# Attention of a hybrid two-layer block: a loop of four rounds, and the same rounds written out and overlapped

## Chip, cores and metric

The program runs on one core of a Trainium2 chip. The metric is the device time of one execution, in microseconds (us): 2309.73 as the median of three runs before the change (2309.22 to 2310.43). Every time below is in us unless it is marked ns.

## What is computed

Two token groups, 128 context tokens (`x_prompt`) and 128 latent tokens (`x_sample`), go through two layers with the same weights. What matters here is the token mixer of a layer: one input projection feeds a windowed attention with a sink (branch A) and a gated delta rule (branch B); their outputs are gated by sigmoids of two more slices of the projection.

```python
def token_mixers(h, P, l, latent):
    q_a, k_a, v_a, qkv_b, z_b, b_b, a_b, gt_a, gt_b = jnp.split(h @ P['w_in'][l], offsets, axis=-1)
    ...
    if latent is None:
        o_a = context_attention(q_a, k_a, v_a, sink)
    else:
        o_a = latent_attention(axial_rope(q_a, rope), axial_rope(k_a, rope), v_a, ctx_k, ctx_v, sink)
    o_b, s_fin = bidir_delta(q_b, k_b, v_b, g_b, beta_b, s0)
    o_b = rmsnorm(o_b, P['dn_norm_g'][l]) * jax.nn.silu(z_b.astype(F32).reshape(B, T, DN_HEADS, DN_DV))
    br_a = o_a.reshape(B, T, Q_W) @ P['w_pa'][l]
    br_b = o_b.reshape(B, T, DN_VW) @ P['w_pb'][l]
    y = (jax.nn.sigmoid(gt_a) * br_a + jax.nn.sigmoid(gt_b) * br_b) @ P['w_o'][l]

def softmax_with_sink(q, k, v, mask, sink):
    s = jnp.einsum('bqhgd,bkhd->bhgqk', qg, k).astype(F32) * (d ** -0.5)
    s = jnp.where(mask, s, NEG_INF)
    p = jax.nn.softmax(jnp.concatenate([s, sk], axis=-1), axis=-1)[..., :-1]
    return jnp.einsum('bhgqk,bkhd->bqhgd', p.astype(v.dtype), v)
```

There are 8 query heads and 2 key heads of 128 channels. A context query sees 128 keys, a latent query 256 (128 cached context keys and the 128 latent ones). After the mixer comes a dense SwiGLU (layer 0) or a router with eight experts of which each token takes two (layer 1).

## The kernel before

The program is written engine by engine: a block of code for SyncE (weights in), GpSimdE, ScalarE, TensorE and VectorE each, all in program order, with semaphores between them. A table `Steps` gives every step of an engine a name and a number; `X.at("name", l, i)` is the semaphore value after which that step of layer `l` and loop turn `i` is done. So the order of the work is the order of the code on each engine, and a wait holds everything behind it on its engine. The index `g` is the token group (0 context, 1 latent) and `ps` the PSUM tensor with its eight banks of 128x512 floats.

A layer runs through these stages. The adaLN rows and the norm. The input projection, 30 weight units of 1 MB: ScalarE copies each unit to a rounded high part (line 436), VectorE subtracts to the low part (441), TensorE multiplies with both (1085, 1088). ScalarE brings the results out of PSUM into `tok`, nine copies `t0` to `t8` (826, 827), of which `t5` to `t8` are the two gate slices. The delta rule: eight heads in four pairs `i`; each pair has six levels `v`, and in each level TensorE does `left` for both heads `s` (1289), ScalarE copies the result out (`evac_t`, 865), TensorE does `right` (1297, 1299) and, in most levels, one unit of adaLN rows for later (`other_rows`, 1103), and VectorE masks the result for the next level (`masked`, 1812). Between these stand the steps that prepare the next pair; the last pair has no next one. After the levels come `values`, `outputs`, the final states (1308 to 1320) and VectorE's sums (1833 to 1840, 1895).

Then attention, a loop of four turns on four engines (GpSimdE 722, ScalarE 927, TensorE 1376, VectorE 1911). Turn `i` handles query heads `i` and `i + 4`, one for each key head `s`, for both groups:

- GpSimdE copies the queries next to each other (`q`, 727); TensorE turns them (`qt`); ScalarE copies them out, scaled (`qe`, 931).
- TensorE multiplies with the keys (`sc`, 1385, 1386).
- VectorE takes the maximum of each row (`mx`, 1916), the maximum with the sink (`mm`, 1920), its negative (`nm`, 1923) and the sink's difference (`sd`, 1927).
- ScalarE takes the exponentials with their sums (`P`, 936) and the sink's (`se`, 941).
- TensorE turns the weights (`pt`), ScalarE copies them out (`pe`, 945), TensorE multiplies with the values (`pv`, 1397 to 1399); VectorE adds and inverts the sums (`dn`, `rc`, 1930, 1933) and scales the result into `tok` (`o`, 1938).

One turn uses one buffer for each of these. TensorE's next `qt` stands behind the `pv` of the turn ahead. Before its loop VectorE waits for the adaLN rows and works them in (`first_rows`, 1617 and 1621, in layer 0; the copy of line 1904 in layer 1; three gain steps, 1909, in both), and GpSimdE takes a power for the delta rule's norm (720). After its loop ScalarE takes the sigmoid of both gate slices in place (949) and waits for VectorE to scale the delta rule's output (`y`, 1945); TensorE turns both branches (line 1067, the helper of all transposes) and the output projections follow, 12 units a layer.

## Time and profile before

| | |
|---|---|
| median of three runs | 2309.73 (2309.22 to 2310.43) |
| profiled execution, its own time | 2314.62 |
| its span, first to last instruction | 2312.8 |
| mean granted TensorE clock | 0.960 |
| busy: TensorE, VectorE, ScalarE, GpSimdE | 91%, 69%, 52%, 8% |

All durations come from the profiled execution, so sums are made against 2314.62, which is 4.89 above the median. The span is 1.8 shorter than that execution's own time. The engines are named PE (TensorE), PEld (its weight loads), DVE (VectorE), ACT (ScalarE), POOL (GpSimdE) and SP (SyncE, which issues the weight transfers). Matmul ends are modelled, and a 128-column fp32 product shows as two records.

### The profile page before, as it was taken

The numbers are of one execution on the slowest core, as the hardware profiler recorded it, in microseconds if no ns is written. First come the engines' busy times: TensorE is split into PE (matmuls) and PEld (weight loads), VectorE is DVE, ScalarE is ACT, GpSimd is POOL, SyncE is SP. The second block draws the span as 40 slices with busy tenths as digits, with TensorE's granted clock in tenths as the row PEclk, the third lists the DMA queues.
The fourth block names the chain that finished last, engine by engine and source line by source line (L and its number), as shares of the span: only waits on it lengthen the run. The fifth ranks groups of instructions, "written<-read, shape, count | busy, mean of one in ns | idle before, by whom it ended". The sixth has DMA issues, their size and how long they took to land.

```text
span 2312.8 us, 30843 instructions
## 1 busy us (share of the span) xinstructions
PE 2115.5 (91%) x11648; PEld 1773.7 (77%) x11648; DVE 1596.0 (69%) x1668; ACT 1204.0 (52%) x1308; POOL 183.2 (8%) x225
## 2 busy tenths in 40 slices
PE   5999898798998999899596999999999999999993
PEld 2988676577997898787475788888788878888882
DVE  3677355555444777454554889888898979888983
ACT  2543333533334544333532677777677767777771
POOL 2020232001000021222100000000000000000000
PEclk9999999798999999999797999999999999999996
DMA  7545355153554454434051999999999999999990
GB/s 278 183 164 182 126 173 192 45 172 107 190 174 145 147 174 155 138 120 154 9 194 61 331 358 363 351 364 361 336 353 351 361 338 352 358 366 355 361 341 21
DMA packets 254542, 537.87 MB, mean 233 GB/s; under 512 B 9540, under 2 KB 56708, under 8 KB 252356
## 3 DMA queue, kind: packets, MB, share of 16 engines
q1 hardware_dynamic: 250596, 526.11, 64.5%
q0 software_dynamic: 3808, 9.80, 1.3%
q8 instruction: 100, 1.64, 0.3%
q14 instruction: 38, 0.31, 0.0%
HBM read 532.21 MB, written 3.67 MB: 232 GB/s over the span
## 4 chain that ended last, share of the span: by engine, by line
PE 45%; issue 6%; DVE 1%; ACT 1%; POOL 0%; DVEq 0%; POOLq 0%; ACTq 0%
PE ps L1085 27%; PE ps L1088 13%; PE ps L1067 1%; PE ps L1503 1%; PE ps L1515 1%; PE ps L1289 0%; PE ps L1297 0%; PE ps L1299 0%; PE ps L1103 0%; ACT wsp L436 0%; PE ps L1097 0%; DVE tok L2094 0%; DVE hreg L1592 0%; DVE qreg L1607 0%; DVE hreg L1595 0%
## 5 line engine op out<-in xcount | busy, mean ns | idle before, releaser
L441 DVE TENSOR_TENSOR wsp<-ring,wsp 128x2048 fp32r<-128x2048 f32 x341 | 776.8, 2289 | 174.8 <-ACT wsp L436 173.5
L436 ACT ACTIVATE wsp<-ring 128x2048 fp32r<-128x2048 f32 x341 | 650.3, 1915 | 263.1 <-PE ps L1088 262.5
L1085 PE MATMUL ps<-wsp,hT 128*128 128x512 f32 (+1 forms) x3328 | 745.9, 372 | 28.4 <-ACT wsp L436 10.5
L1085 PEld LDWEIGHTS ps<-wsp,hT 128*128 128x128 f32 x3328 | 580.7, 191 | 134.3 <-issue 10.7
L1088 PE MATMUL ps<-wsp,hT 128*128 128x512 f32 (+1 forms) x1664 | 388.7, 367 | 0.1
L1088 PEld LDWEIGHTS ps<-wsp,hT 128*128 128x128 f32 x1664 | 290.1, 189 | 52.3 <-DVE wsp L441 0.5
L1085 PE MATMUL ps<-wsp,fT 128*128 128x512 f32 x1072 | 264.9, 391 | 4.0 <-ACT wsp L436 2.6
L441 DVE TENSOR_TENSOR wsp<-qreg,wsp 128x2048 fp32r<-128x2048 f32 x112 | 252.2, 2288 | 12.5 <-ACT wsp L436 11.8
L1085 PEld LDWEIGHTS ps<-wsp,fT 128*128 128x128 f32 x1072 | 201.5, 189 | 45.9 <-issue 2.8
L436 ACT ACTIVATE wsp<-qreg 128x2048 fp32r<-128x2048 f32 x112 | 212.8, 1916 | 10.8 <-PE ps L1088 10.8
L1812 DVE TENSOR_TENSOR dnx<-ps,dnx 128x512 f32<-128x512 f32 x96 | 66.2, 690 | 109.8 <-PE ps L1299 109.3
L1088 PE MATMUL ps<-wsp,fT 128*128 128x512 f32 x536 | 141.5, 389 | 0.0
L1158 PE MATMUL ps<-hT,wsp 128*128 128x256 f32 x1152 | 140.4, 284 | 0.1
L1158 PEld LDWEIGHTS ps<-hT,wsp 128*128 128x128 f32 x1152 | 138.9, 192 | 1.4 <-issue 1.4
L630 POOL TENSOR_TENSOR small<-small 128x2 f32<-128x2 f32 x8 | 5.6, 705 | 1477.6 <-DVE small L1574 1477.6
L1088 PEld LDWEIGHTS ps<-wsp,fT 128*128 128x128 f32 x536 | 100.6, 188 | 20.9
L865 ACT ACTIVATE dnx<-ps 128x256 f32<-128x256 f32 x96 | 36.7, 383 | 136.2 <-PE ps L1289 135.6
L1705 DVE SCALAR_TENSOR_TENSOR hreg<-qreg,small,hreg 128x256 f32<-128x256 f32 x192 | 89.0, 534 | 0.0
L688 POOL TENSOR_TENSOR dnx<-dnx 128x256 f32<-128x256 f32 x96 | 71.2, 767 | 172.8 <-DVE dnx L1792 123.4
L1289 PEld LDWEIGHTS ps<-dnx 128*128 128x128 f32 x384 | 47.1, 191 | 39.7 <-DVE dnx L1812 31.7
L1043 ACT ACTIVATE fT<-ps 128x512 fp32r<-128x512 f32 x56 | 33.6, 599 | 76.0 <-PE ps L1067 76.0
L1299 PE MATMUL ps<-dnx 128*128 128x128 f32 x384 | 70.7, 275 | 0.1
(289 smaller groups left out, 1984.2 us busy)
## 6 DMA issues: line engine op xcount, KB each, us to landing
ring<-in_w_e_up SPq DMA_DIRECT2D x112, 1024.0 KB, 7.6
qreg<-in_w_e_gate SPq DMA_DIRECT2D x110, 1024.0 KB, 6.8
ring<-in_w_e_down SPq DMA_DIRECT2D x110, 1024.0 KB, 6.9
ring<-in_w_in SPq DMA_DIRECT2D x60, 1024.0 KB, 5.3
ring<-in_w_ada SPq DMA_DIRECT2D x48, 1024.0 KB, 5.4
ring<-in_w_ff_gate SPq DMA_DIRECT2D x11, 1024.0 KB, 5.3
ring<-in_w_ff_up SPq DMA_DIRECT2D x11, 1024.0 KB, 5.3
ring<-in_w_ff_down SPq DMA_DIRECT2D x11, 1024.0 KB, 5.6
```

The source lines that it names most:

```text
L436: act.activation(part(u, 0), unit(u), ACT.Copy).then_inc(unit_hi, 1)
L441: dve.tensor_tensor(part(u, 1), unit(u), part(u, 0).bitcast(F32), ALU.subtract).then_inc(unit_lo, 1)
L688: dg.inc(pool.tensor_tensor(AM[s][v % 3], AA[2 * (i % 2) + s], lev[:, v * P:(v + 1) * P].rearrange("p (o k) -> p o k", o=1) .to_broadcast( ...
L865: odn.inc(AC(TM[s], ps[:, 2 * s, 0:256].rearrange("p (g k) -> p g k", g=G), ACT.Copy), "T%d_%d" % (v, s))
L1043: omo.inc(AC(fT[:, b, 0].rearrange("p a b -> p (a b)"), ps[:, 2 + b, :], ACT.Copy), "he%d" % j)
L1085: mm(o, (hi, lo)[x], part(u, 0)[:, c:c + wide], start=(first and x == 0), stop=False)
L1088: ins = mm(o, hi, part(u, 1)[:, c:c + wide], start=False, stop=last)
L1158: ins = mm(ps[:, 2 + n % 6, 256 * c:256 * c + 256], part(up + n, y)[:, k * 256 + c * P:k * 256 + (c + 1) * P], hT[:, x, k, :], start=(k + ...
L1289: ins = mm(ps[:, 2 * s, g * P:(g + 1) * P], AM[s][v % 3][:, g], EE[s][:, 0, g], start=True, stop=True)
L1299: ins = mm(ps[:, b, (2 + g) * P:(3 + g) * P], TM[s][:, g], EE[s][:, 1, g], start=False, stop=True, skip_group_check=True)
L1705: ocv.inc(STT(acc[s], x, w, acc[s], ALU.mult, ALU.add), "t%d%d" % (j, s))
L1812: odn.inc(TT(EE[s].rearrange("p d g k -> p (d g) k"), ps[:, 2 * s + 1, :].rearrange("p (a k) -> p a k", k=P), lev[:, (LEVELS + v - 1) * P: ...
```

## The change

1. The loops of the attention are written out in Python, and each engine's steps of neighbouring rounds are laid into each other: TensorE does the scores of round `i + 1` ahead of the weights' transposes of round `i`, and the product with the values one round later. Queries `qT`, weights `pr` and `prT`, the small columns `am` and the scores' banks are there twice, by `i % 2`.
2. Both key heads `s` share one instruction where they had two: one copy of the queries out of PSUM, one pair of maxima for the rows of both heads, one of each small step, and one multiplication for the result.
3. GpSimdE's copies of the queries are gone; TensorE turns them straight from `tok`.
4. The first round's queries, scores, maxima and exponentials, and the second round's queries, stand inside the last pair of the delta rule: TensorE's at the levels 1, 3 and 4, ScalarE's at 2, 5 and 6, VectorE's at 4.
5. VectorE's adaLN rows and gain steps stand between the rounds instead of ahead of them.
6. The gate slices `t7` and `t8` get their sigmoid at the copy out of PSUM, `t5` and `t6` in place right behind the copies of the keys, ahead of the delta rule. The sigmoid behind the attention is gone.

Loads of ScalarE's function table: the one ahead of the sigmoid stands ahead of `t7` now. In layer 1 the router's exponential (line 1015 before) has none of its own any more, since the attention's exponential is the last function with a table ahead of it.

TensorE, layer 0, the last pair's third level; `left` is the first row, `right` are the rows that alternate. Before:

```order
L1289 MATMUL ps<-dnx 128x128 x4
L1297 MATMUL ps<-dnx 128x128
L1299 MATMUL ps<-dnx 128x128
L1297 MATMUL ps<-dnx 128x128
L1299 MATMUL ps<-dnx 128x128
```

and now (`left` is line 1303, `right` 1311 and 1313):

```order
L1303 MATMUL ps<-dnx 128x128 x4
L1358 MATMUL ps<-hreg,dnx 128x128
L1359 MATMUL ps<-hreg,dnx 128x256
L1358 MATMUL ps<-hreg,dnx 128x128
L1359 MATMUL ps<-hreg,dnx 128x256
L1311 MATMUL ps<-dnx 128x128
L1313 MATMUL ps<-dnx 128x128
```

The scores of the first round (1358, 1359) now stand between `left` and `right` of that level.

TensorE, layer 0, from the last instruction of the delta rule on. Before, with the loop's branch and its waits:

```order
L1320 MATMUL ps<-dnx 128x256
L1376 UNCONDITIONAL_BRANCH
L1376 ISA
L1379 ISA
L1067 MATMUL ps<-con,wba 128x128 x2
```

and now (1081 is the helper of the transposes, 1384 to 1386 the product with the values):

```order
L1334 MATMUL ps<-dnx 128x256
L1358 MATMUL ps<-hreg,dnx 128x128
L1359 MATMUL ps<-hreg,dnx 128x256
L1358 MATMUL ps<-hreg,dnx 128x128
L1359 MATMUL ps<-hreg,dnx 128x256
L1081 MATMUL ps<-con,tok 128x128 x4
L1081 MATMUL ps<-con,dnx 128x128 x6
L1358 MATMUL ps<-hreg,dnx 128x128
L1359 MATMUL ps<-hreg,dnx 128x256
L1358 MATMUL ps<-hreg,dnx 128x128
L1359 MATMUL ps<-hreg,dnx 128x256
L1384 MATMUL ps<-tok,dnx 128x128
```

Where a turn began with queries that GpSimdE had copied, the scores of the second round stand first, then the third round's queries, the first round's transposes, and the third round's scores ahead of the first product with the values.

VectorE, layer 0, behind the delta rule's last small step (1895, now 1962). Before:

```order
L1895 TENSOR_SCALAR small<-small 128x16
L1617 TENSOR_TENSOR mod<-ps,mod 128x512
L1621 SCALAR_TENSOR_TENSOR mod<-mod,hreg 2x512 x2
L1909 SCALAR_TENSOR_TENSOR mod<-mod,hreg 2x1024 x3
L1911 UNCONDITIONAL_BRANCH
```

and now:

```order
L1962 TENSOR_SCALAR small<-small 128x16
L1899 TENSOR_REDUCE small<-ps 128x2 x2
L1902 TENSOR_TENSOR small<-small 128x4
L1904 TENSOR_SCALAR small<-small 128x4
L1905 TENSOR_TENSOR small<-small 128x4
L1981 TENSOR_TENSOR small<-small 128x4
L1983 RECIPROCAL small<-small 128x4
L1668 TENSOR_TENSOR mod<-ps,mod 128x512
L1672 SCALAR_TENSOR_TENSOR mod<-mod,hreg 2x512 x2
L1899 TENSOR_REDUCE small<-ps 128x2 x2
```

The second round's maxima come first, the adaLN rows (1668, 1672) between them and the third round's; a gain step follows each of the later rounds.

The diff, cut to its core:

```diff
-        at_g = steps("attn_pool", 4, both(["q%d"]))
-        at_p = steps("attn_pe", 4, both(["qt%d", "sc%d", "pt%d", "pv%d"]))
...
+        at_p = steps("attn_pe", 1, ["qt0", "sc0", "qt1"] + [x for i in range(4) for x in
+                                                           ["sc%d" % (i + 1)] * (i < 3) + ["pv%d" % (i - 1)] * (i > 0)
+                                                           + ["qt%d" % (i + 2)] * (i < 2) + ["pt%d_0" % i, "pt%d_1" % i]] + ["pv3"])
...
+        QB, SB, TB, VB = 4, ((5, 6), (0, 1)), (2, 3), 7
...
-                                   ACT.Silu if j in (3, 4) else ACT.Copy), "t%d" % j)
+                                   ACT.Silu if j in (3, 4) else ACT.Sigmoid if j > 6 else ACT.Copy), "t%d" % j)
...
+                gt = tok[:, :, T_GA:T_GB]
+                act.wait_ge(evac.sem, evac.at("t6", l))
+                onl.inc(AC(gt, gt, ACT.Sigmoid), "sig")
...
+                def queries(i):
+                    act.wait_ge(at_p.sem, at_p.at("qt%d" % i, l))
+                    if i < 2:
+                        act.wait_ge(dh_v.sem, dh_v.at("at1", l, 3))
+                    oat.inc(AC(qT[i % 2], ps[:, QB, :].rearrange("p (s g t) -> p s g t", s=2, g=G), ACT.Copy, scale=SCALE), "qe%d" % i)
+
+                def weights(i, s):
+                    act.wait_ge(at_v.sem, at_v.at("nm%d" % i, l))
+                    for g in range(G):
+                        oat.inc(AC(pr[i % 2][s][:, g:1 + 2 * g], ps[:, SB[i % 2][s], g * P:(1 + 2 * g) * P]
+                                   .rearrange("p (a b) -> p a b", b=P), ACT.Exp, bias=am[i % 2][2][:, s, g:g + 1],
+                                   accum_out=am[i % 2][3][:, s, g:g + 1]), "P%d" % i)
...
+                        elif v == 2:
+                            queries(0)
+                        elif v == 5:
+                            queries(1)
+                            weights(0, 0)
+                        elif v == 6:
+                            weights(0, 1)
...
-                with act.Fori(0, 4) as i:
+                for i in range(4):
+                    act.wait_ge(at_v.sem, at_v.at("sd%d" % i, l))
+                    oat.inc(AC(am[i % 2][5], am[i % 2][4], ACT.Exp), "se%d" % i)
+                    if i < 2:
+                        queries(i + 2)
...
-                gt = tok[:, :, T_GA:COLS]
-                act.wait_ge(evac.sem, evac.at("t8", l))
-                onl.inc(AC(gt, gt, ACT.Sigmoid), "sig")
+                        act.wait_ge(at_p.sem, at_p.at("pt%d_%d" % (i, s), l))
+                        oat.inc(AC(prT[i % 2][s], ps[:, TB[s], 0:384].rearrange("p (a b) -> p a b", a=3), ACT.Copy), "pe%d_%d" % (i, s))
+                    if i < 3:
+                        weights(i + 1, 0)
+                        weights(i + 1, 1)
...
+                def queries(i):
+                    if i:
+                        pe.wait_ge(at_a.sem, at_a.at("qe%d" % (i - 1), l))
+                    else:
+                        pe.wait_ge(dh_a.sem, dh_a.at("re1", l, 3))
+                    for s in range(2):
+                        for g in range(G):
+                            ins = tr(ps[:, QB, (2 * s + g) * P:(2 * s + g + 1) * P], tok[:, g, (i + 4 * s) * P:(i + 4 * s + 1) * P])
+                    oat.inc(ins, "qt%d" % i)
+
+                def scores(i):
+                    pe.wait_ge(at_a.sem, at_a.at("qe%d" % i, l))
+                    if i == 0:
+                        pe.wait_ge(dh_v.sem, dh_v.at("at1", l, 3))
+                    elif i == 1:
+                        pe.wait_ge(dt_v.sem, dt_v.at("oc0", l, 3))
+                        pe.wait_ge(dt_a.sem, dt_a.at("Sf0", l, 3))
+                    else:
+                        pe.wait_ge(at_a.sem, at_a.at("P%d" % (i - 2), l))
+                    for s in range(2):
+                        b = SB[i % 2][s]
+                        mm(ps[:, b, 0:P], qT[i % 2][:, s, 0], kTb[:, s, 0], start=True, stop=True)
+                        ins = mm(ps[:, b, P:3 * P], qT[i % 2][:, s, 1], kTb[:, s, 1:3].rearrange("p a b -> p (a b)"),
+                                 start=True, stop=True)
+                    oat.inc(ins, "sc%d" % i)
+
+                def weightsT(i):
+                    pe.wait_ge(at_a.sem, at_a.at("P%d" % i, l))
+                    if i == 0:
+                        pe.wait_ge(dt_v.sem, dt_v.at("oc1", l, 3))
+                        pe.wait_ge(dt_a.sem, dt_a.at("Sf1", l, 3))
+                    for s in range(2):
+                        if i:
+                            pe.wait_ge(at_a.sem, at_a.at("pe%d_%d" % (i - 1, s), l))
+                        for k in range(3):
+                            ins = tr(ps[:, TB[s], k * P:(k + 1) * P], pr[i % 2][s][:, k])
+                        oat.inc(ins, "pt%d_%d" % (i, s))
+
+                def mixed(i):
+                    pe.wait_ge(at_a.sem, at_a.at("pe%d_1" % i, l))
+                    if i:
+                        pe.wait_ge(at_v.sem, at_v.at("o%d" % (i - 1), l))
+                    else:
+                        pe.wait_ge(adb_v.sem, adb_v.at("row", l, 1))
+                        pe.wait_ge(ada_v.sem, ada_v.at("row", 1))
+                    for s in range(2):
+                        p_, c = prT[i % 2][s], 2 * P * s
+                        mm(ps[:, VB, c:c + P], p_[:, 0], tok[:, 0, T_V + s * P:T_V + (s + 1) * P], start=True, stop=True)
+                        mm(ps[:, VB, c + P:c + 2 * P], p_[:, 1], cache_v[:, s, :], start=True, stop=False)
+                        ins = mm(ps[:, VB, c + P:c + 2 * P], p_[:, 2], tok[:, 1, T_V + s * P:T_V + (s + 1) * P],
+                                 start=False, stop=True)
+                    oat.inc(ins, "pv%d" % i)
...
+                        elif v == 1:
+                            queries(0)
+                        elif v == 3:
+                            scores(0)
+                        elif v == 4:
+                            queries(1)
...
-                with pe.Fori(0, 4) as i:
...
+                for i in range(4):
+                    if i < 3:
+                        scores(i + 1)
+                    if i:
+                        mixed(i - 1)
+                    if i < 2:
+                        queries(i + 2)
+                    weightsT(i)
+                mixed(3)
...
+                def maxima(i):
+                    m, b = am[i % 2], SB[i % 2][0]
+                    dve.wait_ge(at_p.sem, at_p.at("sc%d" % i, l))
+                    if i > 1:
+                        dve.wait_ge(at_a.sem, at_a.at("P%d" % (i - 2), l))
+                    for g in range(G):
+                        oat.inc(dve.tensor_reduce(m[0][:, :, g:g + 1], ps[:, b:b + 2, g * P:(1 + 2 * g) * P], AX_X, ALU.max), "mx%d" % i)
+                    own(at_v, "mx%d" % i, l)
+                    sink = sinkb.rearrange("p (s h) -> p s h", s=2)[:, :, i:i + 1].to_broadcast([P, 2, G])
+                    oat.inc(TT(m[1], m[0], sink, ALU.max), "mm%d" % i)
+                    own(at_v, "mm%d" % i, l)
+                    oat.inc(TS(m[2], m[1], -1.0, None, ALU.mult), "nm%d" % i)
+                    oat.inc(TT(m[4], sink, m[1], ALU.subtract), "sd%d" % i)
...
+                        elif v == 4:
+                            maxima(0)
...
+                def attended(i):
+                    dve.wait_ge(at_p.sem, at_p.at("pv%d" % i, l))
+                    own(at_v, "rc%d" % i, l)
+                    o = tok[:, :, 0:D].rearrange("p g (s h k) -> p s g h k", s=2, h=4)[:, :, :, i]
+                    oat.inc(TT(o, ps[:, VB, :].rearrange("p (s g k) -> p s g k", s=2, g=G),
+                               am[i % 2][6].rearrange("p s (g o) -> p s g o", o=1).to_broadcast([P, 2, G, P]), ALU.mult), "o%d" % i)
...
-                with dve.Fori(0, 4) as i:
...
+                for i in range(4):
+                    m = am[i % 2]
+                    if i < 3:
+                        maxima(i + 1)
+                    dve.wait_ge(at_a.sem, at_a.at("se%d" % i, l))
+                    oat.inc(TT(m[5], m[5], m[3], ALU.add), "dn%d" % i)
+                    own(at_v, "dn%d" % i, l)
+                    oat.inc(dve.reciprocal(m[6], m[5]), "rc%d" % i)
+                    if i == 0:
+                        own(adb_v, "row", l, 1)
+                        dve.wait_ge(s_gain, 16 * GAIN_DMAS[l])
+                        if l == 0:
+                            wait_lo(dve, u_adb[0] + U_ADB[0] - 1)
+                            first_rows(1, ngh)
+                        else:
+                            dve.wait_ge(s_in, 16 * 3)
+                            owd.inc(CP(condW[:, :, :].rearrange("p k (o e) -> p k o e", e=NEXP),
+                                       wr[:, :, :].rearrange("p k (o e) -> p k o e", o=1).to_broadcast([P, KC, 4, NEXP])), "wr")
+                    else:
+                        attended(i - 1)
+                        gains((2, 4, 5)[i - 1])
+                attended(3)
```

## Rows read from the trace of the kernel before

**Rows 1.** Page, part 4: the chain that ended last, by line, share of the span

```profile
PE ps L1085 27%; PE ps L1088 13%; PE ps L1067 1%; PE ps L1503 1%; PE ps L1515 1%; PE ps L1289 0%; PE ps L1297 0%; PE ps L1299 0%; PE ps L1103 0%; ACT wsp L436 0%; PE ps L1097 0%; DVE tok L2094 0%; DVE hreg L1592 0%; DVE qreg L1607 0%; DVE hreg L1595 0%
```

**Rows 2.** Windows: stretch, length, busy PE, PEld, DVE, ACT, POOL, clock, DMA, GB/s

```profile
366.90:396.94 30.04, 29.10 (x220) 21.43 (x220) 10.70 (x22) 8.62 (x31) 5.75 (x9) 1.00 0.64 219
396.94:443.73 46.79, 28.64 (x121) 22.30 (x121) 23.07 (x84) 19.04 (x67) 10.74 (x13) 0.67 0.03 11
443.73:447.98 4.25, 3.93 (x32) 3.46 (x32) 3.58 (x5) 3.79 (x6) 0.00 (x0) 1.00 0.00 0
...
1102.60:1146.91 44.31, 25.17 (x121) 19.44 (x121) 21.11 (x82) 18.62 (x67) 9.26 (x13) 0.77 0.03 12
1120.27:1137.00 16.73, 10.70 (x59) 8.51 (x59) 7.73 (x36) 6.88 (x28) 2.64 (x6) 0.90 0.04 16
```

**Rows 3.** Waits from 398.5 to 443.7: sum, times, longest

```profile
ACT dnx L936 <- DVE small L1923: 12.0, 4, 3.4
```

**Rows 4.** Timeline, layer 0 (start, length, what; idle before, releaser)

```profile
399.13 0.18 DVE L1895 TENSOR_SCALAR small<-small 128x16 f32<-128x16 f32 x1 [0.99 <-ACT dnx L882]
...
399.39 2.94 POOL L720 TENSOR_TENSOR small<-small 128x16 f32<-128x16 f32 x1 [0.44 <-DVE small L1895]
...
401.46 3.89 DVE L1909 SCALAR_TENSOR_TENSOR mod<-mod,hreg 2x1024 f32<-2x1024 f32 x3
...
403.08 0.69 PE L1067 MATMUL ps<-con,wba 128*128 128x128 f32 x2 [6.14 <-POOL wba L727]
```

**Rows 5.** Groups by shape, 398.5 to 450: busy, mean ns, idle before

```profile
L945 ACT ACTIVATE dnx<-ps 128x384 f32<-128x384 f32 x8 | 3.9, 491 | 1.6 <-PE ps L1067 1.6
...
L1916 DVE TENSOR_REDUCE small<-ps 128x1 f32<-128x256 f32 x8 | 3.3, 414 | 0.0
...
L1916 DVE TENSOR_REDUCE small<-ps 128x1 f32<-128x128 f32 x8 | 2.3, 292 | 6.4 <-PE ps L1386 6.4
...
L1920 DVE TENSOR_SCALAR small<-small 128x2 f32<-128x2 f32 x8 | 1.7, 224 | 0.1
```

**Rows 6.** Timeline: exponentials of one turn, products with the values at either clock

```profile
411.64 0.79 PE L1397 MATMUL ps<-tok,dnx 128*128 128x128 f32 x2
...
413.94 0.63 PE L1399 MATMUL ps<-tok,dnx 128*128 128x128 f32 x2
...
1123.67 0.37 ACT L936 ACTIVATE dnx<-ps,small 128x128 f32<-128x128 f32 x1 [2.74 <-DVE small L1923]
...
1125.27 0.30 ACT L941 ACTIVATE small<-small 128x2 f32<-128x2 f32 x2
...
1135.37 0.48 PE L1397 MATMUL ps<-tok,dnx 128*128 128x128 f32 x2
...
1136.63 0.39 PE L1399 MATMUL ps<-tok,dnx 128*128 128x128 f32 x2
```

**Rows 7.** Timeline: one level of layer 0's last pair

```profile
376.62 0.83 ACT L865 ACTIVATE dnx<-ps 128x256 f32<-128x256 f32 x2 [3.33 <-PE ps L1289]
...
377.06 0.30 PEld L1297 LDWEIGHTS ps<-dnx 128*128 128x128 f32 x2 [0.22 <-ACT dnx L865]
...
378.26 0.69 DVE L1812 TENSOR_TENSOR dnx<-ps,dnx 128x512 f32<-128x512 f32 x1 [2.58 <-PE ps L1299]
```

**Rows 8.** Timeline: the delta rule's first states, the old sigmoid, the copies behind it

```profile
246.13 2.07 PE L1267 MATMUL ps<-dnx,qreg 128*128 128x256 f32 x4 [4.23 <-DMA dnx<-in_state]
...
441.89 3.62 ACT L949 ACTIVATE tok<-tok 128x4096 f32<-128x4096 f32 x1
...
445.98 2.06 ACT L957 ACTIVATE hT<-ps 128x512 fp32r<-128x512 f32 x4 [0.46 <-DVE tok L1945]
```

**Rows 9.** Timeline: the router's table load, layer 1

```profile
1256.66 1.28 ACT L1015 ACT_TABLE_LOAD   x1 [6.66 <-DVE tok L2045]
```

**Rows 10.** Timeline: sixteen records of the output projection, first and second unit

```profile
451.93 6.29 PE L1085 MATMUL ps<-wsp,hT 128*128 128x512 f32 x16 [3.97 <-ACT wsp L436]
...
459.87 3.79 PE L1085 MATMUL ps<-wsp,hT 128*128 128x512 f32 x16
```

122 lines of the change are left out of this document (19 added, 103 removed).

## Prediction

> **What bounds the kernel now.** I read the page's chain of waits first, by line. Two thirds of it are not in the change's reach: the products of the weight units (lines 1085 and 1088) alone hold 40% of the span [rows 1]. The attention hardly appears there as one line, because it is a chain that hops between four engines, so I read its stretch by windows. From the last matmul of the delta rule to the first transpose of the outputs it takes 46.8 us in layer 0 and 44.3 in layer 1; TensorE is busy for 28.64 and 25.17 of them, no other engine for more than 23.07, and the granted clock is 0.67 and 0.77 of full speed. The last pair of the delta rule ahead of it has TensorE busy for 29.10 of 30.04 at a clock of 1.00 [rows 2]. So no engine is the bound in the attention; the order of its steps is. The waits show it: ScalarE's exponentials wait four times for VectorE's small steps, 12.0 in all, up to 3.4 each [rows 3]. The timeline shows the entry: VectorE ends the delta rule's last step at 399.31, GpSimdE's power of 2.94 stands ahead of its copies of the queries, and TensorE starts the first turn at 403.08 after 6.14 idle [rows 4].
>
> **The attention written out.** What bounds it now has to be found among the queues of the new order. I add up two.
>
> TensorE's: per round there are 4 transposes of queries, 12 units of 128 columns and one pass for the scores, 6 transposes of weights, 12 units for the products with the values: 34 units, 136 in four rounds. Of these 20 (first scores, queries of rounds 0 and 1) move into the last pair, so 116 stay. One unit is a twelfth of a turn's twelve records: 1.65 / 12 = 0.1375 at full clock (1135.37 to 1137.02), 2.93 / 12 = 0.244 at the half clock (411.64 to 414.57) [rows 6]. That is 16.0 at full and 28.3 at half clock.
>
> VectorE's: 2.4 until it is free (399.31 against 396.94) [rows 2, 4]. A round's maxima are two reductions over two key heads each, 256 and 512 columns. The two old shapes, 128 and 256 columns, took 292 and 414 ns [rows 5], a slope of 0.95 ns a column, which gives 0.41 and 0.66; three small steps at 0.22 [rows 5] follow, 1.75 in all. The sum and the inverse are two more at 0.22: 0.45. Between them, layer 0's adaLN rows take 2.15 (399.31 to 401.46), layer 1's copy about 0.3 (my estimate from the small steps). A gain step is 3.89 / 3 = 1.3 [rows 4]; the result of a round, 512 columns out of PSUM, is one step like `masked`, 0.69 [rows 7]. Then:
> - free: 2.4;
> - maxima of round 1, its sum, the rows: 4.3 in layer 0, 2.5 in layer 1;
> - maxima of round 2, sum, result, gain: 1.75 + 0.45 + 0.69 + 1.3 = 4.2;
> - maxima of round 3, sum, result: 2.9;
> - the end, a chain that nothing shortens: round 2's products 1.65, round 3's six transposes 0.8, two copies at 0.49 [rows 5], its products 1.65, its result 0.69, a hand-over of 0.22 [rows 7]: 6.0.
>
> That is 19.8 in layer 0 and 18.0 in layer 1. Against TensorE's 16.0 at full clock VectorE's queue is the longer; against 28.3 at half clock TensorE's is. ScalarE has per round four exponentials, a small one, a copy of queries and two of weights: 1.6 (1123.67 to 1125.27) + 0.3 + 0.5 + 1.0 = 3.4 [rows 5, 6], under VectorE's 4.2.
>
> So the clock decides between 18 to 20 and 28. Before, the stretch of layer 0, which began with 6.14 of idle [rows 4], had 0.67 of it, middle turns of layer 1 (1120.27 to 1137.00) had 0.90, and the dense last pair 1.00 [rows 2]. The new order follows the dense pair directly and by the sums leaves TensorE fewer gaps than the turns did, but more than the pair. I take a point a fifth of the way from full to half: 21.5 in layer 0, 20.1 in layer 1, and keep both ends for the range.
>
> The 32 transposes of the outputs ran alone at a clock of 1.00 (443.73 to 447.98) [rows 2], which came up ahead of them. The Trainium skill ("TensorE: Matmul & The Clock Gate", Part 4: PE-mode transpose) says that transposes do not count as a busy TensorE for the clock. Here no row separates this, since products of the same turn ran just before; 10 of a round's units are transposes, so by that rule the stretch leans to the half-clock result, which is a rival below.
>
> **The steps inside the last pair.** Three levels get work between `left` and `right`: 4, 12 and 4 units, at 0.1375 0.55, 1.65 and 0.55. In that place TensorE's weight loads waited 0.22 for ScalarE's copy [rows 7], so each hides 0.22: 2.1 a layer. The lower bound is nothing (another wait of the level ends last), the upper 2.75 (no cover). As TensorE is busy for 29.10 of 30.04 there, I take 2.1. VectorE's first maxima, 1.75, fit into its idle 2.58 of a level; ScalarE's steps, a copy of 0.5 and at most a copy with two exponentials, 1.3, fit into its 3.33 [rows 7]. Where they don't, a level grows by about 1.
>
> **The sigmoids.** `t7` and `t8` take a function instead of a copy at the same place, same columns: nothing. `t5` and `t6` in place are half of the old 3.62: 1.8 a layer, on ScalarE ahead of the delta rule. There the first states wait 4.23 for a DMA of the initial state [rows 8], which hides it; without that cover it costs 1.8 a layer. What goes, the 3.62 behind the attention, gains nothing on its own: the copies behind it waited another 0.46 for VectorE's `y` [rows 8], which still has to come after the last result. With the attention shorter, `y` is what ends last at its end, as now. GpSimdE's copies go, and their time is in the stretch already; its power of 2.94 [rows 4] is wanted for `y` only, twenty us later.
>
> **The router.** The table load of 1.28 in layer 1 [rows 9] stands behind a wait for VectorE; if it ended after that wait it goes from the path whole, otherwise nothing does. I take half, 0.6.
>
> **The sum.** Layer 0: 46.8 - 21.5 - 2.1 = 23.2. Layer 1: 44.3 - 20.1 - 2.1 = 22.1. With 0.6 this is 45.9. The profiled execution before took 2314.62, so 2268.7 in its terms; it stood 4.89 above the median of 2309.73, so the median comes to 2264. With the clock full throughout it would be 24.9 + 24.2 + 0.6 = 49.7, or 2260; with nothing lost in the last pair besides, 2256. The forecast's own range is 2256 to 2270.
>
> **Rivals.**
> - *Half the clock through the whole attention.* For: the stretch before had 0.67 in layer 0, and the new order still has hand-overs. Against: it starts at 1.00 with little idle, and 1120.27 to 1137.00 in layer 1 had 0.90 although TensorE was idle for 6.03 of its 16.73 [rows 2]. TensorE's queue is then 28.3: 46.8 - 28.3 - 2.1 = 16.4, 44.3 - 28.3 - 2.1 = 13.9, with 0.6 30.9: 2279.
> - *The first round is not hidden.* If its exponentials, which share ScalarE's queue with the level's copies, end only with the pair, or the second scores wait for the banks of the outputs, each layer pays one more round of 4.2: 2264 + 8.4 = 2272. For: scores 1 wait for VectorE's sums and the state copies of the last pair. Against: the idle of 2.58 and 3.33 in each level [rows 7].
> - *The gain goes to the weight transfers.* If the output projection or the experts behind it waited for weights, an earlier start would wait there. For: little; the DMA share in the attention is 0.03 [rows 2], so nothing is fetched ahead in it. Against: the same, since the ring is full and a transfer follows TensorE's freeing of a slot, so all moves up together. The time would be the old 2310.
> - *Slower: the clock is at half when the output projection begins, and stays there.* Sixteen records took 6.29 at half and 3.79 at full clock [rows 10], 2.5 more; a unit of 24 such records pays 3.75. A layer has 12 units, so both pay 90, and 2264 + 90 = 2354. It decides from 45.9 / 3.75, so 13 units, on. For: the first unit did start at half clock. Against: the second ran at full [rows 10], as a stretch of dense products follows whatever the attention was.
>
> **How the numbers follow.** The forecast has 0.73, the half clock 0.13, the round that isn't hidden 0.10, the gain that goes to transfers 0.02, the slower one 0.02. The predicted time is 2264. The range reaches from the full clock with no loss in the pair, 2256, to the half clock, 2279. What can be told from no change is 0.2%, 4.6 us: faster 0.96, within 0.02, slower 0.02.
>
> **What would show it.** In the changed profile the stretch from the last product of the delta rule to the first transpose of the outputs should be 18 to 22 long with a clock above 0.85 and TensorE idle for less than 6 of it; at 28 and a clock near 0.5 the first rival holds. The last pair should be about 2 longer, with the added scores at the full-clock pace. The wait for the initial state should still end last ahead of the first pair; if ScalarE's copies end last there, the sigmoid in place costs up to 1.8. VectorE should be the one that TensorE and ScalarE wait for in the stretch; if VectorE waits for TensorE at full clock, my queue is the wrong one. The weight units and experts should keep their pace. The prediction is wrong if the time is over 2279, or if the stretch is as told and the total isn't.

## The result and the profile after

The changed kernel takes 2258.43 as the median of four runs (2252.01 to 2258.51), the kernel before, measured beside it, 2309.47. The ratio of the runs is 0.9763, with a 95% interval of 0.9746 to 0.978; the two medians alone would give 0.9779. On the 2309.73 that the prediction started from, the ratio makes 2255.0 (2251.1 to 2258.9). Forecast were 2264 and a range of 2256 to 2279: the direction held and so did the overlap as the source of the gain, but by the ratio the gain was some 9 larger than the forecast's 45.9 (by the medians 5), and the best estimate lies 1 under the range.

The windows of the changed kernel, with the columns of [rows 2]; the first line is layer 0's last pair of the delta rule, the second the stretch from its last product to the first transpose of the outputs, the third those transposes; then layer 1's pair and stretch:

```profile
364.10:395.16 31.06, 30.53 (x238) 23.51 (x239) 11.88 (x27) 11.19 (x40) 5.76 (x9) 1.00 0.62 212
395.16:412.52 17.36, 14.10 (x104) 12.31 (x103) 14.64 (x39) 11.21 (x47) 5.48 (x5) 1.00 0.08 31
412.52:416.76 4.24, 3.93 (x32) 3.46 (x32) 3.58 (x5) 1.99 (x5) 0.00 (x0) 1.00 0.00 0
...
1046.78:1076.37 29.59, 28.82 (x222) 23.23 (x223) 12.34 (x26) 11.10 (x40) 5.75 (x9) 1.00 0.46 152
1076.37:1092.90 16.53, 14.11 (x104) 12.42 (x103) 12.89 (x37) 11.21 (x47) 5.48 (x5) 1.00 0.08 33
```

The stretches fell from 46.79 and 44.31 to 17.36 and 16.53, at a clock of 1.00 where there were 0.67 and 0.77. TensorE's busy time for the same work, and 20 units less of it, fell from 28.64 to 14.10. The pair, cut the same way before, was this long in either layer:

```profile
367.04:396.94 29.90, 29.10 (x220) 21.40 (x220) 10.55 (x22) 8.58 (x30) 5.75 (x9) 1.00 0.64 220
...
1074.17:1102.60 28.43, 27.43 (x204) 21.16 (x204) 11.02 (x21) 8.50 (x30) 5.74 (x9) 1.00 0.47 157
```

So the steps inside it cost 1.16 a layer. The exponentials' wait of [rows 3], 12.0 in all, is down to 0.2, the last line here (the waits of the stretch of layer 0: engine, line, what is waited for: sum, times, longest):

```profile
PEld ps L1384 <- ACT dnx L899: 2.1, 2, 1.2
ACT dnx L960 <- PE ps L1081: 1.5, 2, 0.9
...
DVE tok L1968 <- PE ps L1386: 0.9, 1, 0.9
...
ACT dnx L899 <- DVE small L1904: 0.2, 1, 0.2
```

And these are all the places where TensorE is idle in the stretch of layer 0 (timeline, idle before each in brackets); they sum to 3.23 of its 17.36:

```profile
397.94 0.49 PE L1358 MATMUL ps<-hreg,dnx 128*128 128x128 f32 x2 [0.33 <-ACT dnx L894]
...
400.04 0.46 PE L1384 MATMUL ps<-tok,dnx 128*128 128x128 f32 x2 [0.52 <-DVE mod L1668]
...
407.27 0.46 PE L1384 MATMUL ps<-tok,dnx 128*128 128x128 f32 x2 [0.96 <-ACT dnx L899]
...
410.13 0.49 PE L1384 MATMUL ps<-tok,dnx 128*128 128x128 f32 x2 [0.63 <-ACT dnx L960]
...
412.52 1.97 PE L1081 MATMUL ps<-con,tok 128*128 128x128 f32 x16 [0.79 <-DVE tok L1968]
```

**Where the time went, by stages.** Between the two profiled executions (spans 2312.8 and 2256.6) lie 56.2. The two stretches give 57.2, the two pairs take 2.3, the router's stage without its table load gives 0.6. The rest cancels nearly: the experts took 975.9 in the execution before, 971.0 in the changed kernel and 969.6 to 971.0 in the runs below, none of which changes their work, so about 4.9 of that profile's length, by which it also stood above its median, is hardly the change's. On the other side the third product of the output projection (29.4 to 30.9 in layer 0, 29.3 to 30.8 in layer 1), the dense layer (209.3 to 211.0) and the router's first stage (11.2 to 12.9) became longer by 1.4 to 1.7 each, 6.3 in all. No instruction was changed there; the section on the prediction comes back to it. Some 2 more were gained in stages not listed.

### The profile page after: what moved, and what is told of

The parts are those of the page before. It is cut to its first block, busy times and chain, and to the rows that moved or that the text cites. A ratio compares the mean times of both kernels' runs of the same rounds, so it can differ in the third digit from the quotient of the medians.

```text
span 2256.6 us, 30202 instructions
## 1 busy us (share of the span) xinstructions
PE 2093.8 (93%) x11648; PEld 1762.5 (78%) x11648; DVE 1581.7 (70%) x1588; ACT 1195.3 (53%) x1291; POOL 174.3 (8%) x209
## 4 chain that ended last, share of the span: by engine, by line
PE 46%; issue 6%; DVE 1%; ACT 0%; POOL 0%; DVEq 0%; ACTq 0%; POOLq 0%
PE ps L1099 27%; PE ps L1102 14%; PE ps L1554 1%; PE ps L1081 1%; PE ps L1566 1%; PE ps L1303 0%; PE ps L1311 0%; PE ps L1313 0%; PE ps L1117 0%; ACT wsp L445 0%; PE ps L1111 0%; PE ps L1126 0%; DVE tok L2152 0%; DVE hreg L1643 0%; DVE qreg L1658 0%
## 5 line engine op out<-in xcount | busy, mean ns | idle before, releaser
L1081 PE MATMUL ps<-con,tok 128*128 128x128 f32 x420 | 60.9, 274 | 13.6 <-DVE tok L2132 5.5
```

What stands on the lines that cost most here:

```text
L1081: return pe.transpose(out, src, con[0:n, K_ID:K_ID + n])
```

## The experiments

Ratios are to the kernel before, measured beside each run, with the 95% interval in brackets. Where the ratios and the medians put two kernels at different distances, both are told. Stretches are those from the delta rule's last product to the first transpose of the outputs, layer 0 and layer 1.

### The sigmoids back behind the attention

The gate sigmoid ahead of the delta rule goes, one behind the rounds comes:

```diff
-                                   ACT.Silu if j in (3, 4) else ACT.Sigmoid if j > 6 else ACT.Copy), "t%d" % j)
+                                   ACT.Silu if j in (3, 4) else ACT.Copy), "t%d" % j)
-                gt = tok[:, :, T_GA:T_GB]
...
+                gt = tok[:, :, T_GA:COLS]
+                act.wait_ge(evac.sem, evac.at("t8", l))
+                onl.inc(AC(gt, gt, ACT.Sigmoid), "sig")
```

> The sigmoids go back to where they were: plain copies for t7 and t8, one sigmoid over both gate slices behind the attention, and with it the table loads of before. Theory A (the prediction: the old sigmoid cost nothing, ScalarE waits 4.68 us for VectorE's y there): the stretch from the delta rule to the output transposes stays at 17.4 and 16.5, ScalarE's 3.62 and a table load of 1.28 overrun the 4.68 by at most 0.3 a layer, the router's load comes back with 0 to 1.3, in all 0 to 2 us slower than the changed kernel (2258 to 2260). Theory B (moving the sigmoids is a real part of the gain, since the shorter attention no longer covers them): 3 to 4 us a layer, 2265 to 2267. Side question: the first states wait 5.57 and 4.94 for their DMA in the changed kernel, 4.23 and 3.94 before. If the early sigmoids on ScalarE are behind that, these waits fall to 4.2 and 3.9 here; if it is the transfer itself, they stay between 4 and 5.6 without order.

Measured: 0.9761 (0.9741 to 0.978), 2256.22. The stretches stay at 17.36 and 16.54. ScalarE's timeline in layer 0 and the router's in layer 1:

```profile
411.66 1.28 ACT L964 ACT_TABLE_LOAD   x1
412.95 3.63 ACT L964 ACTIVATE tok<-tok 128x4096 f32<-128x4096 f32 x1
416.48 2.04 ACT L972 ACTIVATE hT<-ps 128x512 fp32r<-128x512 f32 x4
...
1210.01 1.28 ACT L1030 ACT_TABLE_LOAD   x1 [8.18 <-DVE tok L2104]
```

The copies of the branches start 2.40 behind the end of the stretch (414.08), against 2.25 in the changed kernel: the sigmoid and its load fit into ScalarE's wait for `y` up to 0.15. Moving the sigmoids earned nothing that can be measured. The router's stage is 8.5 again and 7.8 without its load, so half of the 1.28 was on the path. The first states waited 5.25 and 5.30 for their DMA with no early sigmoid, so the early sigmoid is not behind the 5.57 and 4.94 of the changed kernel; why that transfer lands when it does stays open.

### The first round out of the last pair

```diff
-                        elif v == 1:
-                            queries(0)
-                        elif v == 3:
-                            scores(0)
-                        elif v == 4:
-                            queries(1)
...
+                queries(0)
+                scores(0)
+                queries(1)
                 for i in range(4):
                     if i < 3:
                         scores(i + 1)
```

ScalarE's and VectorE's steps of that round move in the same way.

> The first round's queries, scores, maxima and exponentials and the second round's queries stand behind the delta rule instead of inside its last pair; all else as in the changed kernel. Theory A (the pair hides a whole round): the stretch grows by the chain queries 0.6, copy 0.6, scores 1.3, maxima 1.5, exponentials 1.6 and four hand-overs of 0.2, some 6 a layer, the last pair shrinks by 1.1, so 8 to 10 us in all, 2266 to 2269. Theory B (VectorE's queue is the bound, and it begins 2.2 late anyway, so that queries and scores hide there): only the maxima, 1.5 a layer, less the 1.1, so under 2 us, 2258 to 2260. Clock: if the full clock in the stretch comes from following the dense pair without a gap, it falls below 1.00 here, with up to 5 us a layer on top.

Measured: 0.9799 (0.9782 to 0.9817), 2263.76, so 0.0036 or 8.3 more than the changed kernel by the ratios, 5.3 by the medians.

```profile
394.24:416.35 22.11, 16.63 (x121) 14.31 (x119) 16.17 (x44) 14.02 (x57) 5.48 (x5) 1.00 0.06 24
...
1075.84:1097.74 21.90, 16.74 (x121) 14.42 (x118) 14.43 (x42) 14.02 (x57) 5.49 (x5) 1.00 0.06 25
```

The stretches grow by 4.75 and 5.37, the pairs shrink by 1.16 each: 7.8. So the pair hides a round. The clock stays at 1.00 although this round is serial, so the full clock does not come from having the first round inside the pair.

### VectorE's gain steps out of the attention

```diff
                         attended(i - 1)
-                        gains((2, 4, 5)[i - 1])
...
+                low(dve, u_out[l])
+                for m in (2, 4, 5):
+                    gains(m)
```

> VectorE's three gain steps (1.2 us each) leave the attention of both layers and stand behind the first weight split of the output projection. Theory A (VectorE's queue sets the stretch, as the prediction's sum had it): the two gain steps ahead of the last round's maxima go from the path, 2.4 a layer, the stretches fall to 15.0 and 14.1, total 4 to 5 us faster than the changed kernel, 2253 to 2254. Theory B (TensorE's own 14.1 us and the chain at the end set it, and VectorE only trails): TensorE's idle of 0.96 for the last weights is all that can go, under 1 us a layer, total 0 to 2 faster, 2256 to 2258.

Measured: 0.9755 (0.9739 to 0.9771), 2254.1; not to be told apart from the changed kernel. The stretches say more than the time:

```profile
398.17:415.46 17.29, 14.35 (x104) 12.35 (x104) 11.18 (x36) 11.21 (x47) 5.48 (x5) 1.00 0.08 31
...
1075.34:1091.88 16.54, 14.12 (x105) 12.42 (x104) 9.35 (x34) 11.21 (x47) 5.48 (x5) 1.00 0.08 33
```

VectorE loses 3.5 of busy time in either layer and the stretch keeps its length to 0.07. VectorE's queue, on which the prediction's sum was built, is not what sets it.

### The scores computed twice

```diff
-                    for s in range(2):
+                    for s in [0, 1] * (2 if i else 1):
                         b = SB[i % 2][s]
                         mm(ps[:, b, 0:P], qT[i % 2][:, s, 0], kTb[:, s, 0], start=True, stop=True)
```

> TensorE computes the scores of rounds 1, 2 and 3 twice into the same banks, 1.3 us more for each, and everything else is as in the changed kernel. Theory A (hand-overs and the other engines set the new stretch, TensorE has 3.3 idle in it): the extra products fill idle time, the stretches grow by 0 to 1 from 17.4 and 16.5, total 2258 to 2260. Theory B (TensorE's own queue sets it since taking 3.7 from VectorE moved nothing): 3.9 a layer less the idle that they fill, 2.5 to 3.7 a layer, total 2263 to 2266.

Measured: 0.9788 (0.9765 to 0.9812), 2262.55.

```profile
395.95:416.12 20.17, 18.04 (x129) 16.05 (x128) 14.84 (x39) 11.21 (x47) 5.46 (x5) 1.00 0.07 27
...
1081.22:1101.39 20.17, 18.04 (x129) 16.05 (x128) 12.99 (x37) 11.22 (x47) 5.47 (x5) 1.00 0.07 27
```

3.9 more of TensorE's work a layer makes the stretches 2.81 and 3.64 longer. The second scores also delay the maxima behind them, so this run alone does not tell TensorE's queue from the chain behind the scores; that TensorE is busy for 14.10 of 17.36 in the changed kernel and for 18.04 of 20.17 here does. Together with the run before it follows that the new stretch is TensorE's queue, with a few hand-overs that its order leaves open.

### The rounds one after the other, and the same with TensorE kept busy

```diff
                 for i in range(4):
-                    if i < 3:
-                        scores(i + 1)
-                    if i:
-                        mixed(i - 1)
-                    if i < 2:
-                        queries(i + 2)
+                    if i:
+                        scores(i)
                     weightsT(i)
-                mixed(3)
+                    mixed(i)
+                    if i < 2:
+                        queries(i + 2)
```

The other engines follow the same order. The merged instructions, the queries without GpSimdE and the pair's steps stay.

> The rounds are written out with the merged instructions, without GpSimdE's copies and with the first round inside the pair, but no longer laid into each other: scores, transposes and products of one round end before the next round's scores begin. Theory A (the overlap is the gain, as the prediction has it): three rounds of scores 1.3, maxima 1.5, exponentials 1.6, transposes 0.8, copies 0.9, products 1.3, result 0.7 and six hand-overs of 0.2, some 9.3 each at full clock, and half a round for the first, so 31 to 33 a layer, 14 to 16 more than 17.4, and if the clock falls as it did before up to 5 more: 2287 to 2297. Theory B (most of the gain is merged instructions and GpSimdE's copies): at most 6 a layer more, 2262 to 2270.

Measured: 0.9948 (0.9931 to 0.9965), 2298.87, slower than the changed kernel by 42.7 by the ratios and 40.4 by the medians. The second kernel adds to this order, behind each later round's scores, products into a bank that nobody reads:

```diff
                     oat.inc(ins, "sc%d" % i)
+                    for j in range(10 if i else 0):
+                        mm(ps[:, SB[(i + 1) % 2][0], 0:P], qT[i % 2][:, 0, 0], kTb[:, 0, 0], start=True, stop=True)
```

> The serial order again (2298.9), but while TensorE waits for a round's exponentials (3.3 us, three times a layer) it computes ten products of 128 columns that nobody reads, 2.2 us at full clock. Theory A (part of what the overlap gives back is TensorE's clock: gaps drop it, and the work behind them runs at half): the clock of the stretches rises from 0.69 and 0.76 to near 1.00, the products with the values take 1.4 instead of 2.7 and the transposes 0.8 instead of 1.5, some 2 a round, so 6 to 9 a layer less although more is computed, total 2281 to 2287. Theory B (the serial order costs by its chain alone): the stretches stay at 38.4 and 35.6 or grow, total 2298 to 2303.

Measured: 0.9898 (0.9868 to 0.9927), 2287.44. More work, 11.4 less time. The windows, first of the serial order, then of the filled one:

```profile
399.46:437.87 38.41, 23.08 (x105) 20.00 (x105) 14.07 (x38) 11.99 (x47) 5.47 (x5) 0.69 0.04 14
...
1101.79:1137.38 35.59, 20.75 (x105) 17.79 (x105) 12.24 (x36) 11.87 (x47) 5.48 (x5) 0.76 0.04 15
```

```profile
398.54:432.25 33.71, 24.60 (x164) 22.63 (x164) 14.07 (x38) 11.65 (x47) 5.47 (x5) 0.90 0.04 16
...
1092.95:1123.02 30.07, 21.39 (x165) 19.41 (x165) 12.19 (x36) 11.65 (x47) 5.47 (x5) 1.00 0.05 19
```

A round's six transposes of the weights, the second round's in the serial kernel and the third's in the filled one (timelines, layer 0):

```profile
411.20 1.54 PE L1081 MATMUL ps<-con,dnx 128*128 128x128 f32 x6 [3.27 <-ACT dnx L899]
```

```profile
420.00 0.88 PE L1081 MATMUL ps<-con,dnx 128*128 128x128 f32 x6 [1.04 <-ACT dnx L899]
```

Behind 3.27 of idle they took 1.54, behind filled time 0.88. With this the gain can be taken apart, in layer 1, where the filled order had the full clock throughout: 44.31 before, 35.59 in the serial order (8.7 for merged instructions, GpSimdE's copies, VectorE's moved rows and the round in the pair, not told apart further), 30.07 with the clock kept up (5.5 for the clock, less whatever the unread products cost), 16.53 overlapped (13.5 for steps beside each other at one clock).

The Trainium skill ("TensorE: Matmul & The Clock Gate", section "HAM oscillation — how this bites in real kernels") tells of a kernel whose bursts of products each start at the lower clock because TensorE waits between them, and advises to restructure the loop so that TensorE stays at the higher one. The traces agree: in layer 1 the granted clock is 0.76 serial, 1.00 filled and 1.00 overlapped.

### The weights' split ahead of the copies

Behind the attention the changed kernel still has TensorE idle, and so had the one before [rows 10]. The first unit's first sixteen records in layer 0, then in layer 1:

```profile
420.72 6.28 PE L1099 MATMUL ps<-wsp,hT 128*128 128x512 f32 x16 [3.97 <-ACT wsp L445]
...
1101.11 5.50 PE L1099 MATMUL ps<-wsp,hT 128*128 128x512 f32 x16 [3.97 <-ACT wsp L445]
```

```diff
-            return wsp[:, sp_(u) % WRING, x, :]
+            return wsp[:, (sp_(u) + 1) % WRING, x, :]
...
-                act.wait_ge(dy_v.sem, dy_v.at("y", l))
+                high(act, u_out[l])
...
                     oout.inc(rest((hT, bT)[b], h, g, j), "lv%d" % j)
+                    if j == 3:
+                        low(dve, u_out[l])
...
-                pe.wait_ge(out_v.sem, out_v.at("lv7", l))
+                pe.wait_ge(out_v.sem, out_v.at("lv3", l))
...
+                pe.wait_ge(out_v.sem, out_v.at("lv7", l))
                 project(bT, lambda n, g: 4 + 2 * n + g)
```

> ScalarE splits the first weight unit of the output projection before it copies the branches out of PSUM, not after; for that the three slots of the split weights are turned by one, so that this unit's slot does not hold attention buffers. VectorE takes its low part between the low parts of the two branches, ScalarE no longer waits for y, and TensorE begins when the first branch's low parts are there. Theory A (the 3.97 us in which TensorE waits for this split are a cost that both kernels carry, and the idle also drops the clock for the first unit): the unit starts 3 us earlier, and its sixteen first records take 3.8 instead of 6.28 and 5.50, 4.5 to 5.5 a layer, total 2247 to 2250. Theory B (the low parts of VectorE, now later for the second branch and the next units, are what ends last): 0 to 2 a layer, 2254 to 2258.

Measured: 0.9721 (0.9695 to 0.9748), 2244.25, faster than the changed kernel by 9.7 by the ratios and 14.2 by the medians; once more, beside the last run below, 0.9713 (0.9692 to 0.9734), 2245.78. Layer 0's first unit and what had kept ScalarE, now in its idle time:

```profile
409.61 1.91 ACT L445 ACTIVATE wsp<-ring 128x2048 fp32r<-128x2048 f32 x1
412.94 2.06 ACT L971 ACTIVATE hT<-ps 128x512 fp32r<-128x512 f32 x4 [1.42 <-PE ps L1081]
...
416.83 3.92 PE L1099 MATMUL ps<-wsp,hT 128*128 128x512 f32 x16 [0.43 <-DVE hT L1636]
```

From the first transpose of the outputs to this unit it is 4.66 where it was 8.20, and the sixteen records run at full clock. That is two costs with one cause: the wait, 3.54 a layer, and the lower clock behind it, 2.4 in layer 0 (from the first record to the unit's low part 6.12 in the changed kernel, 420.72 to 426.84, and 3.75 here) and 1.6 in layer 1 (5.33 and 3.76). By these rows the gain is 11.1.

The same with the steps of VectorE's `y`, of which the diff shows the first line, ahead of the last round's result, and the gain steps later:

```diff
                         attended(i - 1)
-                        gains((2, 4, 5)[i - 1])
+                dve.wait_ge(dy_g.sem, dy_g.at("rs", l))
                 attended(3)
```

> As the one with the early split, and besides VectorE's three gain steps move behind the second unit's low part and its y ahead of the last round's result. Theory A (y is what the copies and the last transposes wait for once the split is early): TensorE's transposes follow each other without the 0.3 wait, the copies start 1 us earlier, so 0.5 to 1.5 a layer more than the early split alone, total 2244 to 2248. Theory B (the last round's result is delayed by y instead): the stretch grows by 0.5 to 1.3 and the gain over the early split is zero or negative, 2247 to 2251.

Measured: 0.9721 (0.9699 to 0.9743), 2247.07. The transposes follow each other (3.94 instead of 4.66 to the first unit in both layers) and the stretches stay at 17.34 and 16.59, so 0.7 a layer is in the profile; the time doesn't show it.

### Unread products in idle time

First in the changed kernel, in the 3.97 ahead of the first unit:

```diff
+                pe.wait_ge(out_v.sem, out_v.at("lv0", l))
+                for j in range(16):
+                    mm(ps[:, 0, 0:P], tok[:, 0, 0:P], tok[:, 1, 0:P], start=True, stop=True)
                 pe.wait_ge(out_v.sem, out_v.at("lv7", l))
```

> As the changed kernel, but in the 3.97 us in which TensorE waits for the first weight unit of the output projection it computes sixteen products whose results nobody reads, some 3.5 at full clock. Theory A (the clock falls because TensorE idles there): the first unit's sixteen records take 3.8 to 4.0 instead of 6.28 and 5.50, total 3 to 4 us faster, 2254 to 2256. Theory B (the clock falls for another reason, or falls later all the same): the records keep 5.5 to 6.3, total 2258 or up to 1 more.

Measured: 0.9755 (0.9736 to 0.9774), 2253.35; by the time alone it can't be told apart from the changed kernel. The profile is plain:

```profile
415.97 3.74 PE L1464 MATMUL ps<-tok 128*128 128x128 f32 x32
420.10 3.91 PE L1099 MATMUL ps<-wsp,hT 128*128 128x512 f32 x16 [0.40 <-ACT wsp L445]
```

The unit begins as late as in the changed kernel, 8.20 behind the first transpose of the outputs, and its sixteen records take 3.91 where they took 6.28. Then on top of the early split, at three places a layer, ahead of the third product of the output projection and behind either norm:

```diff
+                idle(4)
                 pe.wait_ge(out_v.sem, out_v.at("ml3", l))
...
+                idle(2)
                 pe.wait_ge(nrm_v.sem, nrm_v.at("l11", l, n))
+            def idle(bank):
+                for j in range(14):
+                    mm(ps[:, bank, 0:P], ident, ident, start=True, stop=True)
```

> The early split, and besides fourteen unread products of 128 columns, 3.1 us at full clock, in the 3.5 us in which TensorE waits for VectorE's low parts ahead of the third product of the output projection and ahead of the first product behind each norm, three places a layer. Theory A (an idle TensorE drops its clock there too, and what follows runs at half until it rises again): the projection behind it gets 1 to 1.6 a layer back, the norms' 0 to 2.5 each, total 4 to 10 faster than the early split, 2234 to 2240. Theory B (the clock rises at the same moment whatever TensorE did): 2243 to 2246.

Measured: 0.9715 (0.9687 to 0.9742), 2245.39: nothing over the early split, against the forecast of 4 to 10. The third product's first sixteen records did fall, from 6.60 and 5.78 to 3.94 and 3.93. But behind layer 1's first norm TensorE waits only 1.41 in the early split alone, and the unread products took 4.40. First the early split, then this kernel (the rows ahead of the next product):

```profile
727.84 0.32 PE L1081 MATMUL ps<-con,cwr 120*128 120x120 f32 x1 [1.41 <-DVE hT L1636]
```

```profile
723.71 4.40 PE L1150 MATMUL ps<-con 128*128 128x128 f32 x28
727.94 0.27 PE L1081 MATMUL ps<-con,cwr 120*128 120x120 f32 x1
```

From 723.71 to 727.94 they held TensorE. The dense layer ended 2.54 earlier than in the early split (686.75 and 689.29 for the start of its last pair of units), and of that 0.12 was left at the input projection (730.01 and 730.13). So the last run has them at the projection alone:

> The early split with fourteen unread products in the 3.5 us ahead of the third product of the output projection alone, one place a layer; behind the norms there are none, since there TensorE waits only 1.4 and the products took longer than that at half clock. Theory A (what the last run gained at the projection, 6.60 to 3.94 and 5.78 to 3.93 for the first unit's sixteen records, it gave back behind the norms): 4.5 us faster than the early split of the same call, 2239 to 2241. Theory B (the moment at which the clock rises later on moves too, so that a stage behind loses what this one gains): within 2 of the early split, 2242 to 2246.

> The early split once more, unchanged, beside the run with unread products on the same chip, with more executions: 2243 to 2246 by both theories; it is what the other run of this call is compared with.

Measured: 0.9698 (0.968 to 0.9716), 2241.96, beside 0.9713 and 2245.78 for the early split measured with it.

```profile
466.33 3.29 PE L1483 MATMUL ps<-con 128*128 128x128 f32 x28
469.99 3.93 PE L1099 MATMUL ps<-wsp,hT 128*128 128x512 f32 x16 [0.37 <-DVE hT L1638]
```

3.8 by the medians is near what the two units give by the rows (2.3 and 1.9: 6.24 to 3.93 and 5.90 to 3.96), but the intervals overlap, so the gain is likely and not shown. It has the lowest median of all kernels here.

## Why the prediction missed by a little

- **Direction, place and the overlap: right.** The attention's order was the bound, the overlap is most of the gain (40 to 43 of it goes when the rounds stand one behind the other), and the clock decides a part. What failed is the sum of the new stretch: its clock, its bound and the steps in the pair.
- **The clock: mis-sized.** The sum paid a fifth of the way to the half clock, 1.7 and 2.1. The stretch has 1.00 in both layers, so this term is nothing. The filled run shows that the clock follows whether TensorE works, and the new order leaves it no idle over 0.96. The rival at half clock fell. The Trainium skill ("TensorE: Matmul & The Clock Gate", Part 4: PE-mode transpose) says that transposes do not count as a busy TensorE, which leaned to that rival. Of the stretch's 116 units 32 are transposes, and the trace has a clock of 1.00 throughout.
- **The bound of the stretch: wrong engine.** VectorE's queue came to 19.8 and 18.0, TensorE's to 16.0. Both were too long, TensorE's by 1.9 (14.1 busy for 116 units, 0.122 a unit; the 0.1375 came from a row that ends at 1137.02, while the next transposes start at 1136.85, so 0.17 of its 1.65 belong to the work behind it too). VectorE's small steps run into each other: a round's maxima began at 397.43 and its sum was done at 399.20, 1.77, where 1.75 + 0.45 were counted. What sets the length is TensorE's 14.1 and 3.2 of hand-overs, 17.3 in layer 0. Of the 3.2, 1.9 end with ScalarE and 1.3 with VectorE, where the prediction had VectorE as the one that is waited for. Without the clock's term this step alone missed by 2.4 and 1.5. That the two queues came out near each other hid the mistake; only taking work from the one and adding to the other tells which is the bound.
- **The pair: mis-sized.** 1.16 a layer, not 2.1. The scores in the third level take 1.31 (373.93 to 375.24), not 1.65, and the queries 0.43, not 0.55. TensorE is busy for 1.43 more in layer 0's pair (30.53 against 29.10) and idle for 0.27 less.
- **The sigmoids: right.** Their old place cost nothing that can be measured, shown by moving them back; their new one neither. The wait for the initial state ended last ahead of the first pair, as forecast. In layer 0 of the last two runs ScalarE's steps ended last there, behind waits of 4.18 and 4.14, so this cover is thin.
- **The router: right in size.** 0.63 for the 1.28 of the load, 0.6 forecast.
- **The rivals.** The round that isn't hidden (8.4 over the forecast) is not what happened, but its price is near that of the run that moves it out, 7.8 by the stretches and pairs. No gain went to transfers, and no projection stayed at half clock beyond its first unit.
- **Not forecast:** the 6.3 that stages without a changed instruction lost between the two profiles. In the third product of the output projection it is the lower clock behind an idle TensorE. Its first sixteen records in layer 0, before and in the changed kernel:

```profile
505.43 5.25 PE L1085 MATMUL ps<-wsp,hT 128*128 128x512 f32 x16 [3.50 <-DVE hT L1584]
```

```profile
474.21 6.81 PE L1099 MATMUL ps<-wsp,hT 128*128 128x512 f32 x16 [3.50 <-DVE hT L1635]
```

The granted clock was 0.78 and 0.53 over the first 6.6, and with the 3.50 filled, in the run with unread products at the projection alone, the whole stage took 28.0 in either layer. How long the lower clock lasts differs from run to run: the stage in layer 0 took 29.4 before, in the run with the round behind the pair and in that with the later gain steps, and 30.9 in the changed kernel and with the sigmoids back; the dense layer took its old 209.3 again in four of the runs. There is one profile of the kernel before, so it is not shown that the change causes this loss.

In the terms of the two profiled executions the forecast was 10.2 short (56.1 against 45.9). Of this 3.8 are the clock's term, 3.9 the queue and 1.9 the pair, 9.6 together; the rest is the balance of the experts' 4.9, the 6.3 lost and the 2 gained elsewhere, which the forecast did not have and which nearly cancel by luck.

## What to carry to other kernels

When small steps hop between engines, write the rounds out and let the matrix engine do the next round's first product before this round's last; here it paid twice, since a TensorE that waited less kept its clock (0.76 serial, 1.00 overlapped in layer 1). Before trusting a sum over one engine's queue, shorten that engine and lengthen its rival: here taking 3.5 from VectorE moved nothing and adding 3.9 to TensorE moved 2.8 to 3.6. The output projection paid the wait ahead of it and then the lower clock, so look at such places next: an early split of its weights gave another 10 to 14.

## What the runs showed of the hardware

Products whose result nobody reads made a kernel faster: 11.4 in the serial order, at the cost of sixty more records a layer. Put where TensorE waits less than they take, they cost what they had earned elsewhere: behind layer 1's first norm they took 4.40 in a wait of 1.41.
